# First loads of a decoder layer on two queues, small tables later, and more dummy products

## What was changed

SyncE issues the first weights in two halves, not four quarters, and ScalarE's queue issues the activations x (four transfers) behind a first, small part of the vectors (the norms' gains and the pool scale). The rest of the vectors comes from SyncE. The other loads move back between the pairs: the identity stays behind pair 2; the table and the rest of the vectors stand behind pair 3 (the table was behind pair 2), the caches behind pair 4 (2), `pool_state` behind pair 6 (4), `wgrp` behind pair 8 (4), `conv_state` behind pair 12 (7). TensorE does 14 dummy products at the start, not 8.

```diff
-WARM = 8
+WARM = 14
...
-        w_first = [sem(f"w_first{n}") for n in range(4)]
+        w_first = [sem(f"w_first{n}") for n in range(2)]
...
-            for n in range(4):
-                sp.dma_start(xT[:, 2 * n:2 * n + 2, :], x[:, 2 * n:2 * n + 2, :]).then_inc(x_in[n], 16)
-                sp.dma_start(ring[:, 0, 4 * n:4 * n + 4, :], first[:, 4 * n:4 * n + 4, :]).then_inc(w_first[n], 16)
+            for n in range(2):
+                sp.dma_start(ring[:, 0, 8 * n:8 * n + 8, :], first[:, 8 * n:8 * n + 8, :]).then_inc(w_first[n], 16)
...
                 if i == 2:
                     sp.dma_start(ident[:, :], tables[:, T_IDENT:T_MASK]).then_inc(ident_in, 16)
+                elif i == 3:
                     sp.dma_start(table[:, T_MASK:N_TABLE], tables[:, T_MASK:N_TABLE]).then_inc(table_in, 16)
+                    sp.dma_start(vec[:, V_CONV:N_VEC], vectors[:, V_CONV:N_VEC]).then_inc(vec_in, 16)
+                elif i == 4:
                     sp.dma_start(ckT[:, :], cache_k).then_inc(cache_in, 16)
                     sp.dma_start(cv[:, :], cache_v).then_inc(cache_in, 16)
-                elif i == 4:
+                elif i == 6:
                     sp.dma_start(pstate[:, :, :], pool_state).then_inc(pool_in, 16)
+                elif i == 8:
                     sp.dma_start(wgrp[:, :, :], pool_w).then_inc(pool_in, 16)
-                elif i == RING:
+                elif i == 12:
                     sp.dma_start(cstate[:, :, :, :], conv_state).then_inc(conv_in, 16)
...
-                    if n % 4 == 0:
-                        pe.wait_ge(w_first[n // 4], 16)
+                    if n % 8 == 0:
+                        pe.wait_ge(w_first[n // 8], 16)
...
-            a.dma_start(vec[:, :], vectors).then_inc(vec_in, 16)
+            a.dma_start(vec[:, 0:V_CONV], vectors[:, 0:V_CONV]).then_inc(gain_in, 16)
+            for n in range(4):
+                a.dma_start(xT[:, 2 * n:2 * n + 2, :], x[:, 2 * n:2 * n + 2, :]).then_inc(x_in[n], 16)
...
-            dve.wait_ge(vec_in, 16)
+            dve.wait_ge(gain_in, 16)
...
             dve.wait_ge(table_in, 16)
+            dve.wait_ge(vec_in, 16)
```

More of the change, by code:

```diff
@@ L235, in hybrid_layer @@
         x_in = [sem(f"x_in{n}") for n in range(4)]
-        w_first = [sem(f"w_first{n}") for n in range(4)]
+        w_first = [sem(f"w_first{n}") for n in range(2)]
         w_in = [sem(f"w_in{n}") for n in range(RING)]
-        vec_in, ident_in, table_in = sem("vec_in"), sem("ident_in"), sem("table_in")
+        vec_in, gain_in, ident_in, table_in = sem("vec_in"), sem("gain_in"), sem("ident_in"), sem("table_in")
         cache_in, pool_in, conv_in = sem("cache_in"), sem("pool_in"), sem("conv_in")
```

## The computation

```python
h = rmsnorm(x, g_mix)
z = h @ w_in
u, q, k, v, gl = jnp.split(z, SPLITS, axis=-1)
a = pool_mix(u, pool_prefix, pos0, w_pool_grp, pool_scale)
o, k_state, v_state = attend(q, k, v, sinks)
ga, gb = jnp.split(jax.nn.sigmoid(gl), N_BRANCHES, axis=-1)
mixed = ga * (a @ w_branch_pool) + gb * (o @ w_branch_attn)
x = x + mixed @ w_out
f, conv_state = conv_ffn(x, conv_prefix, g_ffn, w_up, conv_w, conv_b, w_down)
x = x + f
```

## The kernel as it stood

| | before |
|---|---|
| time, median of 3 | 242.5 us (242.26 to 243.38) |
| the profiled execution, span of its slowest core | 241.2 us |
| spans of the 8 cores | 236.8 to 241.2 us |
| TensorE (PE) busy | 228.7 us, 95% |
| VectorE, ScalarE, GpSimd busy | 143.2, 107.0, 65.0 us |
| DMA, 0 to 8 us | 136 GB/s, share 0.71 |
| DMA, 8 to 12 us | 232 GB/s, share 0.90 |
| DMA, 12 to 16 us | 317 GB/s, share 0.99 |
| DMA, 24 to 30 us | 298 GB/s, share 0.96 |
| DMA, 30 to 40 us | 282 GB/s, share 1.00 |

### One profiled run, no edit

One profiled execution on the slowest core, in us unless ns is written; L12 is line 12 of the kernel. 1 busy time (PEld: TensorE's weight loads), 2 busy tenths in 40 slices (PEclk: granted clock), 3 DMA queues, 4 the chain that ended last, 5 costly groups with the idle time before them and its releaser, 6 DMA issues.

```text
span 241.2 us, 4646 instructions; the slowest of 8 cores (236.8 to 241.2 us)
## 1 busy us (share of the span) xinstructions
PE 228.7 (95%) x1818; PEld 222.2 (92%) x1818; DVE 143.2 (59%) x344; ACT 107.0 (44%) x227; POOL 65.0 (27%) x104
## 2 busy tenths in 40 slices
PE   6799799999999999999999999999999999999980
PEld 5579789999889999999999999999999999999970
DVE  1255239906120333533699999999999659677714
ACT  3142003710101002655867667676674478666310
POOL 0004310781000001672023132231313134444402
PEclk9999999999999999999999999999999999999997
DMA  5999999999999989899788989888788888900002
GB/s 113 227 332 268 301 266 321 292 341 301 350 323 304 270 294 266 274 289 306 253 264 283 283 262 296 272 280 276 266 298 254 299 254 295 333 5 3 0 0 94
DMA packets 10676, 60.35 MB, mean 250 GB/s; under 512 B 1504, under 2 KB 2416, under 8 KB 3872
## 3 DMA queue, kind: packets, MB, share of 16 engines
q1 hardware_dynamic: 10224, 59.12, 78.1%
q0 software_dynamic: 288, 0.84, 0.9%
q10 hardware_dynamic: 144, 0.11, 0.2%
HBM read 58.66 MB, written 1.40 MB: 249 GB/s over the span
## 4 chain that ended last, share of the span: by engine, by line
PE 80%; DMA 7%; SPq 5%; ACT 3%; DVE 3%; issue 1%; DVEq 1%
PE PS L372 42%; PE PS L382 20%; PE PS L386 8%; DMA ring<-weights 7%; PE PS L560 4%; SPq L314 2%; ACT prob L636 2%; PE PS L579 1%; SPq L313 1%; PE PS L584 1%; PE PS L442 1%; PE PS L496 1%; PE PS L469 1%; PE PS L536 1%; ACT L642 1%
## 5 line engine op out<-in xcount | busy, mean ns | idle before, releaser
L728 DVE TENSOR_TENSOR rest<-ring,high 128x1024 fp32r<-128x1024 f32 (+1 forms) x39 | 48.8, 1273 | 2.7 <-ACT high L606 2.7
L606 ACT ACTIVATE high<-ring 128x1024 fp32r<-128x1024 f32 (+1 forms) x39 | 40.0, 1036 | 20.6 <-DMA ring<-weights 14.7
L382 PE MATMUL PS<-h,high 128*128 128x276 f32 x176 | 45.3, 343 | 0.0
L372 PE MATMUL PS<-h2g,ring 128*128 128x138 f32 x336 | 44.0, 283 | 0.0
L372 PEld LDWEIGHTS PS<-h2g,ring 128*128 128x128 f32 x336 | 41.0, 190 | 0.0
L386 PE MATMUL PS<-h,rest 128*128 128x138 f32 x176 | 39.9, 227 | 0.0
L1011 POOL TENSOR_TENSOR act<-act,act 128x138 fp32r<-128x138 f32 x22 | 20.1, 915 | 66.1 <-ACT act L670 66.1
L386 PEld LDWEIGHTS PS<-h,rest 128*128 128x128 f32 x176 | 33.5, 191 | 0.0
L382 PEld LDWEIGHTS PS<-h,high 128*128 128x128 f32 x176 | 33.1, 188 | 0.0
L372 PEld LDWEIGHTS PS<-hn,ring 128*128 128x128 f32 x256 | 30.6, 189 | 1.3 <-issue 0.8
L372 PE MATMUL PS<-hn,ring 128*128 128x138 f32 x256 | 31.5, 281 | 0.2 <-ACT gates L642 0.2
(11 more groups left out here) (163 smaller groups left out, 302.1 us busy)
## 6 DMA issues: line engine op xcount, KB each, us to landing
ring<-weights SPq DMA_DIRECT2D x53, 1024.0 KB, 6.6
xT<-x SPq DMA_DIRECT2D x4, 266.0 KB, 7.5
ring<-weights SPq DMA_DIRECT2D x4, 256.0 KB, 8.5
y<-yg SPq DMA_DIRECT2D x2, 207.0 KB, 2.0
u<-uext POOLq DMA_DIRECT2D x1, 336.0 KB, 9.3
table<-tables SPq DMA_DIRECT2D x1, 297.0 KB, 12.1
wgrp<-pool_w SPq DMA_DIRECT2D x1, 256.0 KB, 17.5
y<-yg SPq DMA_DIRECT2D x1, 138.0 KB, 1.9
```

Of the source, the lines that this page charges most:

```text
L372: ins = pe.matmul(out, w, row(n), start=n == 0, stop=n == count - 1)
L382: ins = pe.matmul(out[:, 0:2 * OWN], high[:, split_index(u) % HIGHS, n, :], row.rearrange("p a n -> p (a n)"), start=start, stop=False)
L606: a.activation(high[:, i % HIGHS, first:, :], ring[:, u // 2 % RING, at + first:at + 8, :], ACT.Copy)\
L728: dve.tensor_tensor(rest[:, slot, tiles, :], ring[:, slot, tiles, :], high[:, i % HIGHS, first:, :].bitcast(F32), ALU.subtract).then_inc(r ...
```

## Timing with the edit

The kernel now needs 2.4% more time.

| | before | after |
|---|---|---|
| time, median | 242.38 us (4 runs) | 248.15 us (4 runs, 247.59 to 250.88) |
| ratio of times | | 1.0236, 95% interval 1.0189 to 1.0283 |
| profiled execution, slowest core | 241.2 us | 246.5 us |
| spans of the 8 cores | 236.8 to 241.2 us | 243.4 to 246.5 us |
| last part of x used by VectorE, 8 cores | 12.4 to 14.3 us | 19.6 to 22.8 us |

The change costs 5.8 us, and the medians of the score products' start are 5.8 us apart as well: the loss is there in full by 35 us. The experiment with x back on SyncE's queue has a single undisturbed run (243.73 us), because in its three others two to four cores took 265 to 267 us while the rest ended at 237.8 to 242.5, so it is read by that run and by its trace.

The account below looks back on a forecast made before the run. TensorE was taken as the bound (busy 228.7 of 241.2 us); a lead of about 2.3 us turns into a wait of 1.5 to 3 us for d, leaving about half a microsecond: 242.5 - 0.5 = 242.0 us, range 240.0 to 244.0.

Parts of the forecast that it names:

- x on its own queue beside the weights should let these products end 3 to 4 us sooner: Start of the kernel: the k and v products, which lasted until 19.79 us, were to end 3 to 4 us sooner.
- The dummies: Start of TensorE: fourteen dummy products instead of eight fill the hole between 4.84 us and the first real product at 6.86.
- The stop before the u products: Unit u0's 1.47 us wait for pair 3's weights, until 29.28: 0.5 MB moved behind them was to save 1.8 us.
- a lead of 2.0 to 2.5 us: From unit u0 on, TensorE was to run 2.0 to 2.5 us ahead of the kernel before.
- The late wgrp: Before the pooling product: wgrp lands at 46 to 47.5 us, d is ready at 57.3 to 58.8, TensorE waits 1.5 to 3.
- The way to the slower side: At the pooling product: wgrp no earlier than 48 us, the stop lowers TensorE's pace for some microseconds, 244.0 us; slower 0.22.

## Looking back

### Why the prediction was wrong

The forecast was 242.0 us (240.0 to 244.0), hardly a change; the kernel takes 248.15, 5.8 us more than before.

**The main cause.** x, issued from ScalarE's queue, shares the 16 DMA engines with all weight loads of SyncE's queue. The engines take equally many packets from both queues (129 and 125 from 9 to 13 us), a packet of x has 2.1 KB and one of a weight pair 8 KB, so x got 0.23 of 1.14 MB. Its last part was used at 19.6 to 22.8 us, not 12.4 to 14.3, and the k and v products, the q products and all behind them moved by 5.8 us (median start of the score products of attention, 34.9 against 29.1). With x moved alone and nothing else changed the kernel took 249.41 us (ratio 1.0237); with x moved back and all else of the change kept, 243.73 us (one run); with x left on ScalarE's queue and the weights of pairs 0 to 3 in 2 KB rows, a transfer of x landed 11.3 us after its issue in place of 16.3 (medians). The Trainium skill, DMA: Bandwidth & Descriptors, section "Queues, rings and completion order", says that each engine goes round between the queues that have work, a packet at a time, and that such a packet is typically 9 to 17 descriptors. The trace agrees in so far as both queues moved equally many packets (one row each in this profile); how many rows one turn takes, these counts do not show.

**The step that failed: "x on its own queue beside the weights should let these products end 3 to 4 us sooner".** The k and v products ended 7.2 us later on the slowest core (27.02 against 19.79), and 5.9 us later by the medians of the cores. I took a queue of its own for a path of its own. On one queue, the order of issue had kept x ahead of pairs 1 and 2; a second queue gave that order up. I read the low 136 and 232 GB/s of the first 12 us as room; the rate did rise (146 and 285 GB/s), but x had 0.23 of the 1.14 MB from 9 to 13 us, and weights the rest. The Trainium skill, same page, section "Issuing engines are not separate DMA queues", says that transfers of all issuing engines run on the same 16 engines and interleave, and that issuing from several saves only issue time; here it also lost 5.8 us, by the order that it changed.

**The dummies.** I let fourteen dummy products in place of eight fill the hole before the first real product. They ended at 7.10 us, and the hole was 6.03 us long, until 13.14. The granted clock was 0.50, the 1.2 GHz level, from 12 to 16 us. That slow pace cost nothing by itself on the slowest core: its first eight listed products were through at 17.0 us, and the next quarter of x was used from 16.83.

**The stop before the u products.** It was to shrink by 1.8 us through the 0.5 MB moved behind pair 3. It is gone after the change, but there TensorE comes later anyway. The step had a second fault: it was read on the slowest core. Before the change that core stopped there for 1.47 us, one other for 0.20 us and six not at all, so a lead of 2.0 to 2.5 us was no lead of the kernel. With x on SyncE's queue, and pool_state and wgrp issued behind pair 4 as before, no core stops there, and the time is 242.85 against 242.95 us (ratio 0.9985, 0.9963 to 1.0007): the rest of the change, without the late wgrp, is worth nothing measurable.

**The late wgrp.** I forecast that wgrp lands at 46 to 47.5 us, that GpSimd then needs 11.3 us for d, and that TensorE asks for d at 55.8 and waits. In the changed kernel TensorE never waits there, as it comes 5.5 us late itself; on one core wgrp did end GpSimd's wait, at 48.1 us. Where x is not late the wait shows: with x back on SyncE's queue wgrp ended GpSimd's wait at 44.9 to 48.2 us, and one core asked at 54.9 us and stood 2.73 us; with x on ScalarE's queue and the weights of pairs 0 to 3 in 2 KB rows the stops went up to 3.81 us, and moving wgrp back to its early place took the ratio from 1.0192 to 1.0060. So the direction held, under a condition that the kernel did not meet. One size in it did not: behind a late wgrp GpSimd made d in 9.4 us (48.16 to 57.56), not 11.3. With that, the landing that I forecast would have had d ready at 55.4 to 56.9 us, a wait of 1.1 us at most, not 1.5 to 3.

**The way to the slower side** that I named (wgrp after 48 us and a stop that lowers the pace, 244.0 us) exists in the kernel with 2 KB rows, with the granted clock at 0.51 behind the stop of 3.81 us, but it is not what made the changed kernel slow: there TensorE did not stop for d on any core. The late x was on no list of mine.

### What to carry to other kernels

Before a transfer that the start waits for is put on a second queue, ask what stands on the first behind it: one queue is an order, two queues are a share, and in these runs the share went by packets, so short rows lost against long ones. Urgent loads stay first on the queue that holds the bulk; where they can't, rows of equal length gave them nearly an equal share here (0.48 of 1.07 MB). (To hold the bulk back until they have landed was not tried.) And a wait read on the slowest core alone (1.47 us here, with 0.20 us on one other core and none on six) is no gain of the kernel until the other cores show it.

### What the hardware showed that was not expected

- Equal packets, unequal bytes: 129 packets with 0.91 MB against 125 with 0.23 MB in the same 4 us. With rows of equal size 254 packets held 0.48 MB and 321 held 0.59.
- The record of the granted clock and the pace differ at the start: before the change the first pairs of products are listed with 1.09 us and those from 16.65 us on with 0.61 us, while the granted clock reads 1.00 over that whole stretch. After the change, following 6 us of idleness, the record does show 0.50.
- The length of a stop alone did not tell whether the clock would fall behind it. A stop of 2.73 us before the pooling product was followed by a granted clock of 1.00 and 19 products in 2 us (core 5 with x back on SyncE's queue, 59 to 61 us), and one of 3.81 us by 0.51 and 10 in 2 us. But one of 1.95 us was followed by 0.50 and 10 products in 2 us too (core 2 with 2 KB rows, 62 to 64 us), where one of 2.54 us on core 5 of the same run was followed by 1.00 and 20.
